# Conditioning products of a two-block transformer kernel: fp32 on four 32-column groups, from the loaded weights

## The edit

The 24 conditioning jobs are gone. Their 96 units of weights become aux steps (`ada`), placed one at a time, every second unit, or in groups of four ahead of units of other jobs. An `ada` step is not split: TensorE multiplies the raw fp32 weights with a new fp32 operand `c4`, 32 columns wide (two are not zero). The two tiles of a unit and the two halves of 256 columns go to four groups of 32 output partitions, four matmuls for each step. Four steps accumulate in PSUM bank 3, and then one copy and four stores of two rows each take the result away. The `raw` buffers become a ring of five, and loads are issued in the order of a stream in which each `ada` unit comes three units of other work ahead of its host. The output projections `w_out` and `w_o` of the first block are cut into four jobs of four single-tile units instead of two jobs of four double-tile units, and the four heads of the memory attention are hosted by the second query job and the first two of these projection jobs.

```diff
+RING, LEAD = 5, 3
...
     def job(evac, w, n0, typ, slot, k0=0, nk=KT, n=NW, ready=None, **args):
-        units = [[0, 1], [2, 3], [4, 5], [6, 7]] if nk == 8 else [[0, 1], [2, 3], [4], [5]]
+        units = {8: [[0, 1], [2, 3], [4, 5], [6, 7]], 6: [[0, 1], [2, 3], [4], [5]],
+                 "low": [[0], [1], [2], [3]], "high": [[4], [5], [6], [7]]}[nk]
         jb = Step("job", evac=evac, w=w, n0=n0, typ=typ, slot=slot, k0=k0, nk=nk, cols=n, units=units,
...
-    ada = [dict(l=l, c=c) for l in range(LAYERS) for c in range(6 * D // NW)]
-    n_ada = [0]
-    def ada_job():
-        a = ada[n_ada[0]]
-        n_ada[0] += 1
-        return job("ada", f"ada{a['l']}", a["c"] * NW, "C", None, l=a["l"], c=a["c"], ready={0: [("pp_c4", None, 0, 1)]})
+    def ada_group(*places):
+        for jb, q in places:
+            put(jb, q, "ada")
+    def every(jbs, step=1):
+        return [(jb, q) for jb in jbs for q in range(0, NQ, step)]
...
-    j_o0 = job("res", "w_out", 0, "A", 2, ready=y_ready, res="x")
-    ada_job()
-    j_o1 = job("res", "w_out", 512, "A", 2, res="x")
+    j_oa = [job("res", "w_out", n * NW, "A", 2, nk="low", ready={0: y_ready[0]}, res="x") for n in range(2)]
+    j_ob = [job("res", "w_out", n * NW, "A", 2, nk="high", ready={0: y_ready[2]}, res="x") for n in range(2)]
...
+    ada_group(*every(j_oa, 2))
+    ada_group(*every(j_ob, 2))
...
-    t_c = cross_norm(24, j_vm1, j_o1)
+    ada_group((j_vm1, 0), (j_vm1, 0), (j_vm1, 1), (j_vm1, 1))
+    t_c = cross_norm(24, j_vm1, j_ob[1])
...
-    ada_job()
...
-    mh = [ada_job() for _ in range(5)]
+    j_ma = [job("res", "w_o", n * NW, "A", 1, nk="low", res="x") for n in range(2)]
+    j_mb = [job("res", "w_o", n * NW, "A", 1, nk="high", res="x") for n in range(2)]
...
-    for h in range(HEADS_MEM):
-        m = put(mh[h], 0, "ma", h=h, slot=1, ready=[("cp_done", j_q1, 1, 1)])
-        put(mh[h], 3, "maT", of=m)
-        put(mh[h + 1], 1, "maV", of=m)
-        mas.append(m)
-    j_mo0 = job("res", "w_o", 0, "A", 1, ready={q: [("ma_lo", mas[q], 1, 1)] for q in range(4)}, res="x")
-    ada_job()
-    j_mo1 = job("res", "w_o", 512, "A", 1, res="x")
-    put(mh[4], 3, "ctx_load", after={"pool": [("ma_pv", mas[3], 1, 1)]})
-    t_f = cross_norm(32, ada_job(), j_mo1)
+    for h, (at_s, at_t, at_v) in enumerate((((j_q1, 1), (j_q1, 2), (j_q1, 3)),
+                                            ((j_q1, 2), (j_q1, 3), (j_ma[0], 0)),
+                                            ((j_ma[0], 2), (j_ma[1], 0), (j_ma[1], 1)),
+                                            ((j_ma[1], 0), (j_ma[1], 2), (j_ma[1], 3)))):
+        m = Step("ma", h=h, slot=1, ready=[("cp_done", j_q0 if h < 2 else j_q1, 1, 1)])
+        mas.append((m, at_s, at_t, at_v))
+    for i, place in enumerate([(j_q1, 1), (j_q1, 2), (j_q1, 3)] + every(j_ma)):
+        for kind, at in (("maV", 3), ("maT", 2), ("ma", 1)):
+            for entry in mas:
+                if entry[at] == place:
+                    place[0].aux[place[1]].append(entry[0] if kind == "ma" else Step(kind, of=entry[0]))
+    mas = [entry[0] for entry in mas]
+    for half, jbs in enumerate((j_ma, j_mb)):
+        for jb in jbs:
+            jb.ready = {2 * i: [("ma_lo", mas[2 * half + i], 1, 1)] for i in range(2)}
+    ada_group(*every([j_q0]))
+    ada_group(*every([j_q1]))
+    ada_group(*every(j_ma, 2))
+    ada_group(*every(j_mb, 2))
+    put(j_mb[0], 2, "ctx_load", after={"pool": [("ma_pv", mas[3], 1, 1)]})
+    st_f = Step("pn_stat", res="x", xn="RB", after={"act": [("res_done", j_mb[1], 1, 1)], "dve": []})
+    t_f = Step("T", src="RB", slot=0, scale=("C1", 32), shift=None, imm=1.0, banks=(0, 1, 2, 3), after={"pe": [("pn_xn", st_f, 2, 2)]})
...
-    mods(ups[2].gate, ups[2], 0, "c")
-    mods(ups[3].gate, ups[3], 0, "x")
+    ups[0].gate.aux[0].append(st_f)
+    ada_group(*[(ups[0].gate, 0)] * 4)
+    ups[0].gate.aux[0].append(t_f)
+    for u_ in ups[0:2]:
+        ada_group(*every([u_.gate]))
+        ada_group(*every([u_]))
...
+    mods(ups[3], d0[0], 0, "c")
+    mods(d0[0], d0[1], 0, "x")
...
+    ada_group(*every([ups[4].gate, ups[4]], 2))
+    ada_group(*every([ups[5].gate, ups[5]], 2))
...
+    ada_group(*every(d1, 2))
...
-                if o1 == o2 and (k < 2 or k == 2 and n == 0):
-                    ada_job()
...
+    for i in range(7):
+        ada_group(*every((f1[2:6] + f2[0:6] + f1[6:8] + f2[6:8])[2 * i:2 * i + 2], 2))
...
-    t = ffn(0, "x", ada_job(), wo[1], 2)
-    f1, f2 = mlp_jobs(0, "x", t, (2, 1, 0))
+    f10 = job("relu2", "ff10", 0, "W", 2, c=0, out=1)
+    t = ffn(0, "x", f10, wo[1], 2, (0, 0, 0))
+    st_at, t_at = f10.aux[0][-2:]
+    del f10.aux[0][-2:]
+    for p in (st_at, t_at):
+        ada_group(*[(f10, 0)] * 4)
+        f10.aux[0].append(p)
+    f1, f2 = mlp_jobs(0, "x", t, (2, 1, 0), f10)
...
+    assert sum(p.kind == "ada" for jb in jobs for q in jb.aux for p in q) == LAYERS * 12 * NQ
...
-                 cgate="cg_cp", up="up_mul", ada="ad_cp")
+                 cgate="cg_cp", up="up_mul")
...
-    return jobs, tail
+    units = [(jb, q) for jb in jobs for q in range(NQ)]
+    stream = []
+    for i, (jb, q) in enumerate(units):
+        stream.append((jb, q))
+        if i >= LEAD:
+            host, host_q = units[i - LEAD]
+            stream += [(p, None) for p in host.aux[host_q] if p.kind == "ada"]
+    for at, (x, q) in enumerate(stream):
+        if q is None:
+            x.at = at
+        else:
+            x.at = [*x.at, at] if q else [at]
+    return jobs, tail, stream
...
-    jobs, tail = make_plan()
+    jobs, tail, stream = make_plan()
...
-        loaded = [ctx.enter_context(nc.semaphore(f"unit_loaded{q}")) for q in range(NQ)]
+        loaded = [ctx.enter_context(nc.semaphore(f"unit_loaded{r}")) for r in range(RING)]
...
-        raw = sb("raw", [P, NQ, 2, NW])
+        raw = sb("raw", [P, RING, 2, NW])
...
-        chi = sb("chi", [P, KT, P], F32R)
+        c4 = sb("c4", [P, KT, 32])
...
-        stage = sb("stage", [4, NW])
+        stage = sb("stage", [P, S])
...
+        def ada_weight(p):
+            return A[f"ada{p.l}"][2 * p.j * P:2 * (p.j + 1) * P, p.c * NW:(p.c + 1) * NW].rearrange("(k p) n -> p k n", p=P)
...
+        def raw_part(jb, q):
+            return raw[:, jb.at[q] % RING, 0:len(jb.units[q]), 0:jb.cols]
...
             load(rows(res["x"]), A["x"].rearrange("(m p) d -> p m d", p=P), "x_in")
-            for jb in jobs:
-                if jb.i == 1:
+            for at, (x, q) in enumerate(stream):
+                if q == 0 and x.i == 1:
                     load(PR[0:8, 6, :], A["c"][0].rearrange("(k p) -> k p", p=P), "c_in")
...
                     load(rows(res["c"]), A["mem"].rearrange("(m p) d -> p m d", p=P), "m_in")
-                for q in range(NQ):
-                    if jb.i:
-                        sp.wait_ge(lo_done[q], jb.i)
-                    sp.dma_start(part(raw, jb, q), weight(jb, q)).then_inc(loaded[q], 16)
+                if at >= RING:
+                    prev, prev_q = stream[at - RING]
+                    if prev_q is None:
+                        sp.wait_ge(sem["ad_used"], prev.n + 1)
+                    else:
+                        sp.wait_ge(lo_done[prev_q], prev.i + 1)
+                if q is None:
+                    sp.dma_start(raw[:, at % RING], ada_weight(x)).then_inc(loaded[at % RING], 16)
+                else:
+                    sp.dma_start(raw_part(x, q), weight(x, q)).then_inc(loaded[at % RING], 16)
             for m in range(2):
...
-            stages = dict(wsT=ws_load, toep=toep, ba=ba, ctx_load=ctx_load, modfin=modfin, modT=mod_t, gb=gb, tab=tab)
+            def ada(p):
+                if p.j == NQ - 1:
+                    pool.wait_ge(sem["ad_cp"], p.n // NQ + 1)
+                    for v in range(2):
+                        for h in range(2):
+                            pool.dma_start(mod_dram.ap()[p.l, v:4:2, p.c * NW + h * S:p.c * NW + (h + 1) * S],
+                                           stage[32 * h + v:32 * h + v + 65:64, :]).then_inc(sem["ad_st"], 16)
+            stages = dict(wsT=ws_load, ada=ada, toep=toep, ba=ba, ctx_load=ctx_load, modfin=modfin, modT=mod_t, gb=gb, tab=tab)
...
-                if jb.evac == "ada":
-                    wait(pool, ev("ad_cp", jb))
-                    pool.dma_start(mod_dram.ap()[jb.l, :, jb.n0:jb.n0 + NW], stage[:]).then_inc(sem["ad_st"], 16)
...
+            def ada(p):
+                if p.j == 0:
+                    free(p)
+                    pe.wait_ge(sem["pp_c4"], 1)
+                pe.wait_ge(loaded[p.at % RING], 16 * (p.at // RING + 1))
+                for i in range(2):
+                    for h in range(2):
+                        g = 32 * (2 * i + h)
+                        t = mm(aps[g:g + 32, 3, 0:S], c4[:, 2 * p.j + i, :], raw[:, p.at % RING, i, h * S:(h + 1) * S],
+                               start=p.j == 0, stop=p.j == NQ - 1)
+                t.then_inc(sem["ad_used"], 1)
...
```

(39 more changed lines are left out.)

## The computation

```python
x = first_block(x, mem, ...)      # dilated/moba attention, memory attention, gated conv MLP
for l in range(2):                # second_block
    mod = (jax.nn.silu(c) @ ada_w[l] + ada_b[l])[:, None, :]
    sh1, sc1, g1, sh2, sc2, g2 = jnp.split(mod, 6, axis=-1)
    modc = jax.nn.silu(c_ctx) @ ada_w[l] + ada_b[l]
    ...
    h = modulate(rms_norm(x, mix_pre_g[l]), sh1, sc1)
    ...
```

## Where the time went without the edit

| | before |
|---|---|
| time, median of 3 | 2246.73 us |
| span of the profiled execution | 2243.5 us |
| PE busy | 2120.1 us (95%) |
| DVE busy | 1688.1 us (75%) |
| ACT busy | 1225.1 us (55%) |
| chain that ended last | PE 76%, DVE 13%, ACT 5%, issue 3%, DMA 2% |
| memory traffic | 394.32 MB, mean 176 GB/s |

### One profiled run, no edit

One profiled execution on the slowest core, in us unless ns is written; L12 is line 12 of the kernel. 1 busy time (PEld: TensorE's weight loads), 2 busy tenths in 40 slices (PEclk: granted clock), 3 DMA queues, 4 the chain that ended last, 5 costly groups with the idle time before them and its releaser, 6 DMA issues.

```text
span 2243.5 us, 31012 instructions
## 1 busy us (share of the span) xinstructions
PE 2120.1 (95%) x12005; PEld 1844.8 (82%) x12005; DVE 1688.1 (75%) x2618; ACT 1225.1 (55%) x1651; POOL 58.3 (3%) x112
## 2 busy tenths in 40 slices
PE   7989989998998999999999999989989999997997
PEld 6777879996887887988887788779878878877996
DVE  6676677776778987766687898775687889976555
ACT  5554664555656546555556654555555675454543
POOL 3000000000000000000000000000000000000000
PEclk9999999999999999999999999989999999998999
DMA  7545775666645444677654444556555444454663
GB/s 248 183 154 172 233 256 171 220 216 221 198 151 158 139 143 150 198 228 241 210 184 126 141 132 150 173 176 185 171 179 169 143 136 134 148 162 141 189 186 115
DMA packets 203810, 394.32 MB, mean 176 GB/s; under 512 B 14007, under 2 KB 16563, under 8 KB 203664
## 3 DMA queue, kind: packets, MB, share of 16 engines
q1 hardware_dynamic: 198368, 381.74, 53.6%
q0 software_dynamic: 5296, 10.60, 1.6%
HBM read 390.98 MB, written 1.30 MB: 175 GB/s over the span
## 4 chain that ended last, share of the span: by engine, by line
PE 76%; DVE 13%; ACT 5%; issue 3%; DMA 2%; DVEq 0%; ACTq 0%
PE gps L1059 14%; PE gps L1061 13%; PE gps L1060 13%; PE gps L1066 9%; PE gps L1068 8%; PE gps L1067 8%; DVE wlo L1862 4%; ACT whi L1375 2%; PE aps L1018 2%; PE aps L863 2%; PE aps L994 1%; DMA raw<-ada_w 1%; DVE Yc L1705 1%; PE gps L1053 1%; PE aps L1025 1%
## 5 line engine op out<-in xcount | busy, mean ns | idle before, releaser
L1862 DVE TENSOR_TENSOR wlo<-raw,whi 128x1024 fp32r<-128x1024 f32 (+1 forms) x728 | 872.5, 1212 | 399.8 <-ACT whi L1375 396.2
L1375 ACT ACTIVATE whi<-raw 128x1024 fp32r<-128x1024 f32 (+1 forms) x728 | 756.8, 1049 | 633.9 <-PE gps L1061 364.4
L1059 PE MATMUL gps<-whi,ohi 128*128 128x512 f32 x1624 | 653.8, 403 | 11.2 <-DVE olo L1733 5.0
L1061 PE MATMUL gps<-whi,olo 128*128 128x512 f32 x1624 | 635.5, 391 | 0.0
L1060 PE MATMUL gps<-wlo,ohi 128*128 128x512 f32 x1624 | 635.3, 391 | 0.0
L1066 PE MATMUL gps<-ohi,whi 128*128 128x256 f32 x1760 | 504.8, 287 | 0.6 <-issue 0.5
L1067 PE MATMUL gps<-olo,whi 128*128 128x256 f32 x1760 | 499.4, 284 | 0.0
L1068 PE MATMUL gps<-ohi,wlo 128*128 128x256 f32 x1760 | 499.3, 284 | 0.0
L1059 PEld LDWEIGHTS gps<-whi,ohi 128*128 128x128 f32 x1624 | 306.8, 189 | 79.7 <-issue 11.3
L1061 PEld LDWEIGHTS gps<-whi,olo 128*128 128x128 f32 x1624 | 306.4, 189 | 65.8
L1060 PEld LDWEIGHTS gps<-wlo,ohi 128*128 128x128 f32 x1624 | 307.1, 189 | 61.2
(11 more groups left out here) (279 smaller groups left out, 1645.7 us busy)
## 6 DMA issues: line engine op xcount, KB each, us to landing
raw<-w_in SPq DMA_DIRECT2D x232, 512.0 KB, 3.8
raw<-w_ff SPq DMA_DIRECT2D x192, 512.0 KB, 4.3
raw<-ada_w SPq DMA_DIRECT2D x96, 512.0 KB, 4.8
raw<-w_out SPq DMA_DIRECT2D x32, 512.0 KB, 4.1
raw<-w_attn_o SPq DMA_DIRECT2D x24, 512.0 KB, 3.3
raw<-w_gmlp_o SPq DMA_DIRECT2D x24, 512.0 KB, 3.3
raw<-w_conv_o SPq DMA_DIRECT2D x24, 512.0 KB, 4.2
raw<-w_gate SPq DMA_DIRECT2D x20, 512.0 KB, 4.4
```

Source lines behind the costliest of these rows:

```text
L1059: mm(om, ah, whi[:, q, i, :], start=first, stop=False)
L1061: t = mm(om, al, whi[:, q, i, :], start=False, stop=last)
L1375: A_(part(whi, jb, q), part(raw, jb, q), ACT.Copy).then_inc(hi_done[q], 1)
L1862: tt(part(wlo, jb, q), part(raw, jb, q), f32(part(whi, jb, q)), ALU.subtract).then_inc(lo_done[q], 1)
```

## Expected

TensorE, busy for 95% of the span, was taken to bound the kernel. The terms -107 + 82 - 12 sum to -37 us, with perhaps a few more from shorter splits: 2208 us forecast, range 2172 to 2248 us.

## Timing with the edit

The edit hardly moved the run time (-0.3%).

The changed kernel takes 2239.15 us (median of 19 runs) against 2245.29 us for the kernel before (19 runs as well). One run of each was far slower (2637.97 us at a granted clock of 0.746, and 4508.62 us), which moves neither median, and the ratio is that of the fast runs. The ratio is 0.997, with a 95% interval of 0.9963 to 0.9977: about 6 us faster, where 37 us were forecast. The profiled executions have spans of 2243.5 and 2239.0 us.

The account below looks back on a forecast made before the run.

Parts of the forecast that it names:

- The conditioning jobs and their waits go: 107 us.: On TensorE: 24 conditioning jobs, 88 us of matmuls, and 18.9 us of waits for the low halves go, 107 us together.
- A step costs 0.65 us and 0.2 us for the change of work.: On TensorE: four overlapping column groups take 0.65 us a step, plus 0.2 us for changing work; 96 steps add 82 us.
- The strongest rival: On TensorE: the four groups do not overlap, 96 steps take 167 us, time 2295 us; no chance of its own given.
- Some 12 us of the steps are hidden in waits for a normalisation.: Some twenty steps stand where TensorE idles for a normalisation; 12 us of their work was counted as hidden.
- The lesser rival is the loads.: First block: 1 MB asked for in about 3.5 us, near 300 GB/s, may run the ring dry; no chance given.
- The memory attention comes out even.: Memory attention: it loses its filler but now overlaps query and output products; expected to come out even.

## Review

### Why the prediction was wrong

**The main cause of the small gain.** The changed kernel takes 2239.15 us where 2208 us were forecast, because TensorE waits 45.5 us (26 times) for conditioning weights, most of it because they are asked for too late. With the loads kept as they are and only the wait taken away the kernel took 2205.50 us, 33.7 us less, and with one more raw buffer 2214.71 us. Without these waits the forecast would have been met within 3 us.

**"The conditioning jobs and their waits go: 107 us."** This term was right. TensorE's waits for the splits of conditioning weights, 18.7 us, are gone from the profile, and so are 24 jobs of 3.7 us. With these terms taken off the kernel before, and 0.78 us added for each step, the time of a kernel with a fourth of the steps and no conditioning loads comes out at 2157.4 us, and 2157.34 us were measured; so close a fit is in part chance, as the runs of one kernel spread over some us.

**"A step costs 0.65 us and 0.2 us for the change of work."** The overlap was right, the price a little too dear. A step shows as 0.64 us, and leaving out 21 steps between two groups of transposes saved 16.31 us, 0.78 us each. So 96 steps are 75 us, not 82 us. The strongest rival, that the four groups run one after another and the kernel takes 2295 us, is out: eight passes over the full width take 1.89 us in the same trace, a step 0.64 us.

**"Some 12 us of the steps are hidden in waits for a normalisation."** The size fits roughly, the way does not. With the loads kept and the wait for them taken away, TensorE waited 35.4 us for normalised rows, no less than the 34.6 us before; the 17.4 us of the changed kernel mean for the most part that it was waiting for loads in their place. Taken from 2245.4 us, the terms as measured (-88, -18.7 and +75 us) give 2213.7 us for that kernel, and it took 2205.50 us, so some 8 us were hidden, an estimate, where 12 were forecast; this and the cheaper steps nearly cancel. When, without any conditioning loads, three of four steps were left out, 18.6 of 56 us did not come back, but idle time grew by only 5.5 us, and the mean granted clock was 0.981 instead of 0.987. So part of what steps in a wait are worth may be that TensorE's clock stays up, for which the forecast had no term; how much of the 18.6 us that is was not measured. And the cover is not free: in the normalisation ahead of the second block's first MLP the stage grew from 32.7 to 38.0 us, because its eight steps ended after the normalised rows were ready. Without waits for loads it is 31.9 us.

**"The lesser rival is the loads."** This is the step that failed. It was named, as a ring that may run dry at 1 MB in 3.5 us, but had no term in the sum, and TensorE waited 45.5 us. The forecast looked at the rate and not at when a load may be issued. The timeline gives the reason: a conditioning load was issued at 338.45 us, 0.03 us after VectorE had finished a split that it had put off for 4.4 us of convolution work, and landed after 4.1 us, which is the usual time; TensorE had wanted the data at about 338.6 us. Before the change a late split of an ordinary unit did little harm, 2.5 us of waits in all: by the buffers up to four units of split weights could lie ready between it and TensorE. A conditioning step reads the raw buffer itself and has no such stock, so a delay of VectorE or ScalarE reaches TensorE through the ring. Loading two units ahead instead of three, with the same five buffers and the same bytes, took 2221.25 us: a later place in the stream binds the load to an earlier split. The second long wait, 7.6 us in the normalisation ahead of the second block's first MLP, has the same cause: its load was issued 0.02 us after a split that stood behind the normalisation on VectorE.

**What remains of the rate.** The rate had a part. The 26 loads that TensorE waited for took 3.8 to 7.0 us to land, and what lies above the usual 4.2 us adds up to 18 of the 45.5 us, an estimate from the timelines; the other 27.5 us come from the late issue. With the loads two units ahead, an ordinary load behind three conditioning loads took 9.8 us to land and held ScalarE, and through it TensorE, for 11 us. Without any conditioning load the kernel took 2194.86 us, 10.6 us less than with the loads and no wait for them. So the load traffic and the slots that it holds have a cost too, about a fourth of the 44.3 us between the changed kernel and the one without loads. Which of the two it is was not told apart.

**"The memory attention comes out even."** Missed on the good side: from the cross norm to the norm of the gated MLP it is 92.5 us after 109.0 us. Of the 16.5 us some 12 are no merit of the new order, as the stage lost seven and a half conditioning jobs of 3.7 us for 20 steps of 0.78 us, and 8.7 us of the waits for loads lie in it. The gated MLP behind it paid with 19.7 us (204.9 to 224.6 us): it took 28 steps where four and a half jobs had been, 5 us more, and 12.2 us of the waits for loads lie in it.

### What to carry to other kernels

Data that an engine reads straight from a load buffer have no stock behind them. When such loads share a ring with buffers that are freed by other engines, work out for each load which instruction frees its slot and how long before its use that can be; the distance in the stream alone (three units here) misleads, and a larger one was worse than a smaller one (2239.15 against 2221.25 us). Steps that fill a wait must end before the wait would have, loads included; else they lengthen it (38.0 against 32.7 us).

### What the runs showed of the hardware that was not expected

- Four 32-column groups overlapped for the most part: eight fp32 passes of 256 columns took 0.64 us from first start to last end, little more than the 0.38 us of one instruction, and 0.78 us of TensorE's time with the switch from and to other work. Eight passes over the full width took 1.54 us from the start of the first to the start of the work behind them.
- Waiting also made the work around it dearer. In the 18 us from 1450 to 1468 us the granted clock was 0.67 on average, so part of the time at 1.2 GHz and part at 2.4 GHz. It was 1.00 up to 1455 us; then TensorE idled for 7.6 us, and the steps behind that wait, from 1463 us on, ran at 0.50, which is 1.2 GHz, and took 1.08 us instead of 0.64 us. Over the kernel TensorE was busy for 9.2 us less without the waits for loads (2091.7 against 2100.9 us).
- With work in a wait the granted clock stayed higher: in the normalisation ahead of the second block's first MLP, 31.9 us either way, it was 0.97 with eight steps and 0.86 with two.
- A load that is issued among others lands later: conditioning loads of 512 KB took 3.8 to 7.0 us, and an ordinary one behind three of them 9.8 us.

The stretch in the changed kernel: its length, then the busy time of each engine with the number of instructions, the granted clock, the DMA share and GB/s.

```profile
1450.00:1468.00 18.00, 6.72 (x67) 1.66 (x65) 10.60 (x33) 4.90 (x10) 2.67 (x5) 0.67 0.67 238
```
